# Weight loads in pairs of 1 MB from the 33rd item on, in a decoder layer on 8 cores

## The chip, the cores and the metric

The kernel runs as one program on all 8 NeuronCores of one Trainium2 chip. Each core computes 128 of the 1,024 tokens and streams all of the weights for itself. The metric is the device time of the slowest core in microseconds (us). The median before is 397.81 us over 2 runs (397.02 and 398.6).

## The reference

One layer with `D_MODEL` 1024, `SEQ` 1024, `BATCH` 1, `DEPTH` 1, `D_FF` 2816, all in float32. `mod` is a product of the SiLU of one condition vector with a 1024 x 9216 matrix.

```python
cond = jax.nn.silu(c)
mod = (cond @ w_ada[l] + b_ada[l])[:, None, :]
sh1, sc1, g1, sh2, sc2, g2, sh3, sc3, g3 = jnp.split(mod, N_MOD, axis=-1)
h = x * (1 + sc1) + sh1
x = layer_norm(DN_ALPHA * x + 0.5 * (1 + g1) * swiglu(h, ffn1_w_gate_up[l], ffn1_w_down[l]), ln1_g[l], ln1_b[l])
h = x * (1 + sc2) + sh2
proj = h @ w_in[l]
q, k, v, u, b_gate, c_gate = jnp.split(proj, split_at, axis=-1)
...
attn_out = sliding_window_sink_attention(q, k, v, attn_sinks[l])
conv_out = short_gated_conv(u, b_gate, c_gate, conv_w[l])
mix = jnp.concatenate([attn_out, conv_out], axis=-1) @ w_out[l]
x = layer_norm(DN_ALPHA * x + (1 + g2) * mix, ln2_g[l], ln2_b[l])
h = x * (1 + sc3) + sh3
x = layer_norm(DN_ALPHA * x + 0.5 * (1 + g3) * swiglu(h, ffn2_w_gate_up[l], ffn2_w_down[l]), ln3_g[l], ln3_b[l])
```

The sliding window is 128 tokens, so a core needs its own 128 tokens (`OWN`) and the 128 before them (`HALO`) up to the keys and values, and only its own after that.

## The kernel before

**Items.** All weights lie in HBM as 230 items of 128 partitions x 1024 float32 (512 KB), in the order in which they are loaded (`STREAM`). This text numbers them by their place there: #0 to #229. 158 are pieces of the matrices, 72 are units of `w_ada` (128 columns of it with the full depth of 1024 along the free axis). Every item goes into one of 16 slots of the buffer `raw` (`RAW_SLOTS`).

**Who reads a slot.** A piece of the two feed-forward blocks (FFN1, FFN2) is split into two float32r numbers: ScalarE writes `w_hi` (L934), then VectorE writes the rest `w_lo` (L1184), both into 12 further slots; TensorE makes three products from them (L516 to L518). The raw slot is free when `w_lo` is written (semaphore `piece_lo`). A unit is multiplied with the condition and summed by VectorE (L1190), and its slot is free after that (`unit_summed`). The 26 pieces of the mixer (q, kv, b, u, c, out) are read by TensorE directly from `raw` (L531, L775, L882); their slots are free after the last product (`first_pieces_of_a_product_used`, `q_done`, `kv_done`, `b_done`, `uc_done`, `out_projected`).

**Which slot.** `raw_slots()` walks through `STREAM` and gives each item the slot whose present item is expected to end first: for the most part by place in `STREAM`, and for the 52 items #116 to #167 by a list written by hand, `MIXER_ENDS`.

**The order of the loads.** SyncE (SP) issues every load, in the order of `STREAM`, on one queue: it waits until the slot's former item has been used, and issues the next. A load that waits holds up all that are behind it. Each slot has its own semaphore for the landing.

**The stages.** #0 to #31 are the first sixteen units and the first sixteen gate/up pieces, at the start. #32 on are the rest of FFN1 with units between them (to about #115), then those of the mixer stage (#116 to #167, with the first pieces of FFN2 and units among them), then FFN2 and at the end the last units: #224 to #229 are units of the last gate, #220 and #221 too.

**VectorE's order in the mixer.** It is written by hand. After the halo's normalisation: the sum of #133, `w_lo` of #134 and #135, the sums of #140 and #141 (`sum_units(LATE[8:10])`), the rotation of the halo's keys (`rope_k(HALO)`, L1480 to L1483), the row `residual(1, 0)`, the sum of #142 (`sum_units(LATE[10:11])`), and then the softmax of the heads, two at a time (`softmax_max`, L1512, which takes TensorE's scores of L789). TensorE transposes those keys (L757), multiplies the last b pieces (L531), makes the first scores, then `conv_inputs(0)` (L775), then the second scores (L789), for which it waits until the first two softmax masks have been applied; then further `conv_inputs`, the values and the out projection (L882). VectorE then sums five units, writes `w_lo` of four pieces, #160 to #163, and normalises (L1286 and on), and FFN2 begins (L516).

**The end.** VectorE sums #227 and #228, takes the last product (L1273), sums #229, and from these the last gate's columns, the last residual and the last normalisation follow.

Of the kernel before, what the change touches and what calls it, by code (L numbers as in the profile page):

```python
# [21 lines left out]
P = 128  # L22
# [38 lines left out]
PIECE = 1024  # L61
# [34 lines left out]
def gate_piece(c, i, block=0):  # L96
    return (FFN2_0 if block else 0) + PER_CHUNK * c + i
# [158 lines left out]
def raw_slots():  # L256


    mixer = {n: AT[MIXER[0]] + i for i, n in enumerate(MIXER_ENDS)}
    held, slot, before = [None] * RAW_SLOTS, {}, {}  # L260
    for n in STREAM:
        s = min(range(RAW_SLOTS), key=lambda j: -1 if held[j] is None else mixer.get(held[j], AT[held[j]]))
        slot[n], before[n], held[s] = s, held[s], n
    return slot, before


# [1 line left out]


def raw_count(n):  # L270
    return sum(RAW_SLOT[m] == RAW_SLOT[n] for m in STREAM[:AT[n] + 1])

# [14 lines left out]
def build(nc, t, out):  # L289
    with ExitStack() as ctx:  # L290
# [3 lines left out]
        def sem(name):  # L294
            return ctx.enter_context(nc.semaphore(name))
# [34 lines left out]
        def raw_place(n):  # L330
            return raw[:, RAW_SLOT[n], :]
# [132 lines left out]

        def wait_loaded(eng, n):

            eng.wait_ge(s_raw[RAW_SLOT[n]], 16 * raw_count(n))

        def wait_lo(eng, n):

# [9 lines left out]

        @block.sync
        def _(sp):
            def load(n):

                before = RAW_BEFORE[n]
                if before is None:
                    pass
                elif before >= N_PIECES:
                    sp.wait_ge(s_unit, UNIT_COUNT[before])
                elif before in SPLIT_AT:  # L490
                    wait_lo(sp, before)
                else:
                    wait_released(sp, before)
                sp.dma_start(raw_place(n), t["weights"][AT[n]]).then_inc(s_raw[RAW_SLOT[n]], 16)  # L494

            sp.dma_start(cond_in, t["cond"][:, :]).then_inc(s_crow, 16)
            sp.dma_start(x[OWN][:], t["x"][OWN]).then_inc(s_x, 16)
            sp.dma_start(x[HALO][:], t["x"][HALO]).then_inc(s_x, 16)
            rows_at = AT[gate_piece(FIRST + 2, 0)]
            for n in STREAM[:rows_at]:  # L500
                load(n)
            sp.dma_start(mask[:], t["mask"][:, :]).then_inc(s_mask, 16)
            sp.wait_ge(s_h, KT)
# [1116 lines left out]
def weight_items(w1, d1, w_in, w_out, w2, d2, w_ada):  # L1620
# [77 lines left out]
```

## Time and profile before

| | us |
|---|---|
| median of the runs before | 397.81 |
| the profiled execution | 398.24 |
| its span on the slowest core (core 4) | 396.4 |
| spans of the 8 cores | 394.1 to 396.4 |
| TensorE busy | 363.3 |
| VectorE busy | 331.6 |
| ScalarE busy | 190.6 |

What the profiled execution takes beyond its span is 1.8 us. TensorE's matmuls overlap, so that its busy time says when it had work and not how well it used it. In the rows below PE is TensorE, PEld its weight load, DVE is VectorE, ACT is ScalarE and SPq is SyncE's queue of DMA issues. L numbers are lines of the kernel before.

### The profile page before, as it was taken

To read this page: it belongs to the slowest core of one execution; us is meant where nothing else is said; L and a number is where in the kernel's file an instruction comes from. 1 tells how busy PE (TensorE), PEld (TensorE's weight loads), DVE (VectorE), ACT (ScalarE), POOL (GpSimd) and SP (SyncE) were. 2 spreads that over 40 slices of the span, in tenths; PEclk is the share of its full clock that TensorE was granted. 3 is DMA by queue.
4 is the path that set the end of the run, shared out by engine and by line. 5 is a ranking of instruction groups with operands and counts; after the bars stand their busy time and mean duration, and the time that the engine had idled before them with its cause. 6 is when DMAs were issued, how large, how long until landed. Compare 5 with 4: busy or idle time off the path is not lost.

```text
span 396.4 us, 4823 instructions; the slowest of 8 cores (394.1 to 396.4 us)
## 1 busy us (share of the span) xinstructions
PE 363.3 (92%) x1652; PEld 283.5 (72%) x1652; DVE 331.6 (84%) x570; ACT 190.6 (48%) x284; POOL 0.2 (0%) x4
## 2 busy tenths in 40 slices
PE   3379897999999999999899999999998999999990
PEld 1358775778888888888687576884576888888780
DVE  0688998699879998988767967979899999999966
ACT  2344437564344444454304264424197687887220
POOL 0000000000000000000000000000000000000000
PEclk9999999999999999999999999999999999999996
DMA  6999999999999999999999998999999999999901
GB/s 163 336 338 341 336 306 348 334 345 309 328 345 336 330 308 346 335 342 308 336 339 336 328 293 273 318 329 303 339 346 343 331 301 350 342 346 293 348 6 53
DMA packets 34322, 122.80 MB, mean 310 GB/s; under 512 B 3949, under 2 KB 4333, under 8 KB 34298
## 3 DMA queue, kind: packets, MB, share of 16 engines
q1 hardware_dynamic: 33866, 122.36, 93.7%
q8 instruction: 13, 0.21, 0.2%
q10 hardware_dynamic: 432, 0.14, 0.2%
q14 instruction: 11, 0.09, 0.1%
HBM read 121.96 MB, written 0.52 MB: 309 GB/s over the span
## 4 chain that ended last, share of the span: by engine, by line
PE 71%; DMA 10%; DVE 9%; SPq 4%; ACT 3%; issue 2%; DVEq 0%; ACTq 0%
PE banks L516 18%; PE banks L518 17%; PE banks L517 17%; DMA raw<-weights_dram 10%; PE banks L531 5%; SPq L494 4%; DVE w_lo L1184 4%; PE banks L775 4%; PE banks L882 4%; ACT w_hi L934 2%; PE banks L598 2%; DVE raw L1190 1%; PE banks L566 1%; PE banks L571 1%; PE banks L807 1%
## 5 line engine op out<-in xcount | busy, mean ns | idle before, releaser
L1184 DVE TENSOR_TENSOR w_lo<-raw,w_hi 128x1024 fp32r<-128x1024 f32 x132 | 156.0, 1221 | 12.7 <-ACT w_hi L934 11.9
L934 ACT ACTIVATE w_hi<-raw 128x1024 fp32r<-128x1024 f32 x132 | 133.9, 1055 | 29.8 <-DMA raw<-weights_dram 22.0
L516 PE MATMUL banks<-w_hi,h_hi_lo 128*128 128x512 f32 x264 | 106.8, 404 | 12.7 <-DVE w_lo L1184 11.8
L518 PE MATMUL banks<-w_hi,h_hi_lo 128*128 128x512 f32 x264 | 104.1, 394 | 0.0
L517 PE MATMUL banks<-w_lo,h_hi_lo 128*128 128x512 f32 x264 | 104.0, 394 | 0.0
L1190 DVE SCALAR_TENSOR_TENSOR raw<-raw,cond_row 128x1024 f32<-128x1024 f32 x72 | 86.7, 1219 | 13.5 <-DMA raw<-weights_dram 13.1
L516 PEld LDWEIGHTS banks<-w_hi,h_hi_lo 128*128 128x128 f32 x264 | 50.2, 190 | 25.2 <-issue 13.5
L518 PEld LDWEIGHTS banks<-w_hi,h_hi_lo 128*128 128x128 f32 x264 | 50.2, 190 | 11.0
L517 PEld LDWEIGHTS banks<-w_lo,h_hi_lo 128*128 128x128 f32 x264 | 50.4, 191 | 9.8
L516 PE MATMUL banks<-w_hi,a_hi 128*128 128x512 f32 x132 | 53.4, 404 | 2.1 <-DVE a_lo L1277 1.6
L518 PE MATMUL banks<-w_hi,a_lo 128*128 128x512 f32 x132 | 51.6, 391 | 0.0
L517 PE MATMUL banks<-w_lo,a_hi 128*128 128x512 f32 x132 | 51.5, 390 | 0.0
L940 ACT ACTIVATE sg<-banks 128x256 f32<-128x256 f32 x33 | 12.7, 384 | 56.7 <-PE banks L518 56.7
L516 PEld LDWEIGHTS banks<-w_hi,a_hi 128*128 128x128 f32 x132 | 24.8, 188 | 8.2 <-DVE a_lo L1277 2.4
L518 PEld LDWEIGHTS banks<-w_hi,a_lo 128*128 128x128 f32 x132 | 24.8, 188 | 5.4
L517 PEld LDWEIGHTS banks<-w_lo,a_hi 128*128 128x128 f32 x132 | 24.8, 188 | 4.9 <-issue 0.2
L946 ACT ACTIVATE a_hi<-banks 128x256 fp32r<-128x256 f32 x33 | 12.6, 382 | 30.4 <-PE banks L598 24.8
L1273 DVE TENSOR_TENSOR prod<-sg,banks 128x256 f32<-128x256 f32 x33 | 13.7, 417 | 12.0 <-ACT sg L940 12.0
L1277 DVE TENSOR_TENSOR a_lo<-banks,a_hi 128x256 fp32r<-128x256 f32 x33 | 13.9, 421 | 7.7 <-ACT a_hi L946 7.2
L531 PE MATMUL banks<-raw,h_own 128*128 128x512 f32 (+1 forms) x48 | 18.1, 523 | 0.0
L952 ACT ACTIVATE h_hi_lo<-gate_row,affine 128x256 fp32r<-128x256 f32 x8 | 4.8, 601 | 24.5 <-DVE affine L1209 24.5
L775 PE MATMUL banks<-h_own,raw 128*128 128x130 f32 x128 | 15.4, 278 | 0.0
(149 smaller groups left out, 243.9 us busy)
## 6 DMA issues: line engine op xcount, KB each, us to landing
raw<-weights_dram SPq DMA_DIRECT2D x230, 512.0 KB, 17.8
x_own<-x_dram SPq DMA_DIRECT2D x1, 512.0 KB, 5.5
x_halo<-x_dram SPq DMA_DIRECT2D x1, 512.0 KB, 8.7
out_dram<-x_own SPq DMA_DIRECT2D x2, 256.0 KB, 2.1
mask<-mask_dram SPq DMA_DIRECT2D x1, 128.0 KB, 17.7
cols<-cols_dram ACTq DMA_DIRECT2D x1, 70.0 KB, 6.6
ident<-ident_dram ACTq DMA_DIRECT2D x1, 64.0 KB, 2.2
gate_row<-rows_dram SPq DMA_DIRECT2D x1, 48.0 KB
```

What stands on the lines that cost most here:

```text
L494: sp.dma_start(raw_place(n), t["weights"][AT[n]]).then_inc(s_raw[RAW_SLOT[n]], 16)
L516: pe.matmul(ps, st_hi, mv_hi, start=first, stop=False)
L517: pe.matmul(ps, st_hi, mv_lo, start=False, stop=False)
L518: return pe.matmul(ps, st_lo, mv_hi, start=False, stop=last)
L531: return pe.matmul(ps, mixer_h(tile, k), w_raw, start=k == 0, stop=k == KT - 1)
L775: mm = pe.matmul(bank[6 + i % 2][:, 2 * P * m:2 * P * m + P + 2], w_raw[:, k % 4, at], h_own[:, k, :], start=k == 0, stop=k == KT - 1)
L882: return pe.matmul(out_banks[i], a, raw_place(OUT_P + k)[:, HALF * i:HALF * (i + 1)], start=k == OUT_ORDER[0], stop=k == OUT_ORDER[-1])
L934: act.activation(w_hi[:, i % SPLIT_SLOTS, :], raw_place(n), ACT.Copy).then_inc(s_hi, 1)
L1184: dve.tensor_tensor(w_lo[:, s, :], raw_place(n), w_hi[:, s, :].bitcast(F32), ALU.subtract).then_inc(s_lo, 1)
L1190: dve.scalar_tensor_tensor(raw_place(n), raw_place(n), 1.0, cond_row[:], ALU.mult, ALU.mult, accum_out=sums[:, u:u + 1]).then_inc(s_unit, 1)
L1273: dve.tensor_tensor(prod[:, p % 2, :], sg[:, p % 2, :], gu_bank(p)[:, CHUNK:], ALU.mult).then_inc(s_prod, 1)
L1277: dve.tensor_tensor(a_lo[:, p % 2], prodT_bank(p), a_hi[:, p % 2].bitcast(F32), ALU.subtract).then_inc(s_alo, 1)
```

## The change

From #32 on, two neighbours of `STREAM` are loaded by one DMA of 1 MB: 99 pairs (#32 and #33, #34 and #35, ..., #228 and #229). In HBM the two items of a pair now lie next to each other in each partition, so that a partition reads 8 KB in one piece. In `raw` a pair goes into two neighbouring slots, an even one and the next, so the 16 slots are 8 slot pairs; `raw_slots()` takes the slot pair whose later item is expected to end first. SyncE waits for the former items of both slots. Both items of a pair have one semaphore for their landing (`two_items_loaded0` to `7`). The first 32 loads are as before. Nothing changes in the order of any compute engine.

```diff
+SINGLE = 2 * GU * FIRST
+LOADS = [(n,) for n in STREAM[:SINGLE]] + [tuple(STREAM[i:i + 2]) for i in range(SINGLE, len(STREAM), 2)]
...
-    for n in STREAM:
-        s = min(range(RAW_SLOTS), key=lambda j: -1 if held[j] is None else mixer.get(held[j], AT[held[j]]))
-        slot[n], before[n], held[s] = s, held[s], n
+
+    def ends(j):
+        return -1 if held[j] is None else mixer.get(held[j], AT[held[j]])
+    for load in LOADS:
+        w = len(load)
+        s = w * min(range(RAW_SLOTS // w), key=lambda j: max(ends(w * j + i) for i in range(w)))
+        for i, n in enumerate(load):
+            slot[n], before[n], held[s + i] = s + i, held[s + i], n
...
-            eng.wait_ge(s_raw[RAW_SLOT[n]], 16 * raw_count(n))
+            eng.wait_ge(s_raw[RAW_SLOT[n]] if AT[n] < SINGLE else s_pair[RAW_SLOT[n] // 2], 16 * raw_count(n))
...
-                sp.dma_start(raw_place(n), t["weights"][AT[n]]).then_inc(s_raw[RAW_SLOT[n]], 16)
+
+            def load(items):
+
+                for n in items:
+                    wait_free(n)
+                n, at = items[0], AT[items[0]]
+                if len(items) == 1:
+                    sp.dma_start(raw_place(n), t["weights"][P * at:P * at + P]).then_inc(s_raw[RAW_SLOT[n]], 16)
+                else:
+                    sp.dma_start(raw[:, RAW_SLOT[n]:RAW_SLOT[n] + 2, :].rearrange("p s n -> p (s n)"),
+                                 t["weights"][P * at:P * at + 2 * P].rearrange("(p s) n -> p (s n)", s=2)
+                                 ).then_inc(s_pair[RAW_SLOT[n] // 2], 16)
...
+    return np.concatenate([np.stack([items[n] for n in load], 1).reshape(len(load) * P, PIECE) for load in LOADS], 0)
```

SyncE's queue in the mixer stage of the kernel before, the loads #131 to #145; what stands in brackets is what must have ended in the slot first (`piece_lo`: a split piece, `unit_summed`: a unit, the others: pieces that TensorE reads directly):

```order
L494 DMA raw<-weights_dram 128x1024 [waits piece_lo]
L494 DMA raw<-weights_dram 128x1024 [waits unit_summed] x5
L494 DMA raw<-weights_dram 128x1024 [waits piece_lo] x2
L494 DMA raw<-weights_dram 128x1024 [waits first_pieces_of_a_product_used] x3
L494 DMA raw<-weights_dram 128x1024 [waits q_done]
L494 DMA raw<-weights_dram 128x1024 [waits unit_summed]
L494 DMA raw<-weights_dram 128x1024 [waits piece_lo] x2
```

And the same place of the changed kernel, the pairs #132 and #133 up to #146 and #147:

```order
L517 DMA raw<-weights_dram 128x2048 [waits unit_summed]
L517 DMA raw<-weights_dram 128x2048 [waits piece_lo,unit_summed]
L517 DMA raw<-weights_dram 128x2048 [waits first_pieces_of_a_product_used]
L517 DMA raw<-weights_dram 128x2048 [waits q_done,first_pieces_of_a_product_used]
L517 DMA raw<-weights_dram 128x2048 [waits piece_lo]
L517 DMA raw<-weights_dram 128x2048 [waits unit_summed]
L517 DMA raw<-weights_dram 128x2048 [waits first_pieces_of_a_product_used,unit_summed]
L517 DMA raw<-weights_dram 128x2048 [waits unit_summed,kv_done]
```

Before, the loads of #140 and #141 waited for two q products and that of #142 for the end of q (the last of the three `first_pieces_of_a_product_used` is #141's, `q_done` is #142's). Now the pair #140 and #141 goes into slot pair 7 and waits for `w_lo` of #134 and #135 (the fifth row), and the next pair, #142 and #143, goes into the same slot pair 7 and waits for the sums of #140 and #141 (the sixth row).

VectorE's order at that place before:

```order
L1190 SCALAR_TENSOR_TENSOR raw,sums<-raw,cond_row 128x1024 [waits item_loaded9,rope_done]
L1184 TENSOR_TENSOR w_lo<-raw,w_hi 128x1024 [waits piece_hi] x2
L1535 COPY h_own<-gate_row 128x8x2 [waits mixer_h_ready]
L1190 SCALAR_TENSOR_TENSOR raw,sums<-raw,cond_row 128x1024 [waits item_loaded5]
L1190 SCALAR_TENSOR_TENSOR raw,sums<-raw,cond_row 128x1024 [waits item_loaded6]
...
L1322 TENSOR_TENSOR x_own<-x_own,banks_5 128x512 [waits ln_row_spread,rope_done]
L1190 SCALAR_TENSOR_TENSOR raw,sums<-raw,cond_row 128x1024 [waits item_loaded7]
```

And in the changed kernel, with its own line numbers (L1215 is the sum, L1209 is `w_lo`):

```order
L1215 SCALAR_TENSOR_TENSOR raw,sums<-raw,cond_row 128x1024 [waits two_items_loaded4,rope_done]
L1209 TENSOR_TENSOR w_lo<-raw,w_hi 128x1024 [waits piece_hi] x2
L1560 COPY h_own<-gate_row 128x8x2 [waits mixer_h_ready]
L1215 SCALAR_TENSOR_TENSOR raw,sums<-raw,cond_row 128x1024 [waits two_items_loaded7] x2
...
L1347 TENSOR_TENSOR x_own<-x_own,banks4_5 128x512 [waits ln_row_spread,rope_done]
L1215 SCALAR_TENSOR_TENSOR raw,sums<-raw,cond_row 128x1024 [waits two_items_loaded7]
```

Nothing has moved in VectorE's order; its three sums waited for three slots of their own, and now all wait for slot pair 7, which must be loaded twice in this stretch.

## Rows read from the trace of the kernel before

**Rows 1.** The page: span; busy time by engine; DMA rate by slice; chain that ended last

```profile
span 396.4 us, 4823 instructions; the slowest of 8 cores (394.1 to 396.4 us)
...
PE 363.3 (92%) x1652; PEld 283.5 (72%) x1652; DVE 331.6 (84%) x570; ACT 190.6 (48%) x284; POOL 0.2 (0%) x4
...
GB/s 163 336 338 341 336 306 348 334 345 309 328 345 336 330 308 346 335 342 308 336 339 336 328 293 273 318 329 303 339 346 343 331 301 350 342 346 293 348 6 53
...
PE 71%; DMA 10%; DVE 9%; SPq 4%; ACT 3%; issue 2%; DVEq 0%; ACTq 0%
```

**Rows 2.** Windows, core 4: busy us of each engine, clock, DMA share, GB/s

```profile
64.00:80.00 16.00, 14.72 (x67) 11.49 (x68) 11.72 (x18) 10.46 (x16) 0.00 (x0) 1.00 1.00 343
80.00:220.00 140.00, 138.49 (x625) 112.08 (x624) 119.49 (x207) 62.12 (x92) 0.00 (x0) 1.00 1.00 332
...
235.00:240.00 5.00, 4.98 (x24) 3.83 (x22) 4.26 (x6) 2.52 (x4) 0.00 (x0) 1.00 0.65 229
...
300.00:377.00 77.00, 75.44 (x338) 60.92 (x337) 72.97 (x83) 53.45 (x67) 0.00 (x0) 1.00 1.00 330
```

**Rows 3.** Timeline of ScalarE: start, us, line, operation

```profile
64.01 1.06 ACT L934 ACTIVATE w_hi<-raw 128x1024 fp32r<-128x1024 f32 x1
65.18 0.38 ACT L946 ACTIVATE a_hi<-banks 128x256 fp32r<-128x256 f32 x1
```

**Rows 4.** Timeline of TensorE at the last FFN1 pieces

```profile
189.67 0.50 PE L516 MATMUL banks<-w_hi,h_hi_lo 128*128 128x512 f32 x1 [0.55 <-DVE w_lo L1184]
```

**Rows 5.** Loads by line in 223.7 to 224.0: the issue of #140

```profile
L494 SPq DMA_DIRECT2D raw<-weights_dram x1: 430/430/430, 223.6 to 223.6; - x1
```

**Rows 6.** Loads by line in 237.0 to 237.2: #144, us to landing

```profile
L494 SPq DMA_DIRECT2D raw<-weights_dram x1: 328/328/328, 237.0 to 237.0; - x1
...
DMA to landing us min/median/max: 4.1/4.1/4.1
```

**Rows 7.** Loads by line in 359.55 to 359.8: #229, us to landing

```profile
L494 SPq DMA_DIRECT2D raw<-weights_dram x1: 1546/1546/1546, 359.6 to 359.6; - x1
...
DMA to landing us min/median/max: 18.1/18.1/18.1
```

**Rows 8.** Timeline of VectorE in the mixer stage

```profile
235.74 2.36 DVE L1184 TENSOR_TENSOR w_lo<-raw,w_hi 128x1024 fp32r<-128x1024 f32 x2 [2.95 <-ACT w_hi L934]
...
238.09 1.22 DVE L1190 SCALAR_TENSOR_TENSOR raw<-raw,cond_row 128x1024 f32<-128x1024 f32 x1
...
240.78 0.19 DVE L1483 TENSOR_TENSOR mixer_rows<-mixer_rows 128x32 f32<-128x32 f32 x1
...
241.61 1.22 DVE L1190 SCALAR_TENSOR_TENSOR raw<-raw,cond_row 128x1024 f32<-128x1024 f32 x1
...
244.93 0.69 DVE L1512 SCALAR_TENSOR_TENSOR mixer_rows<-banks,mask 128x512 f32<-128x512 f32 x1 [2.10 <-PE banks L789]
...
246.65 0.69 DVE L1512 SCALAR_TENSOR_TENSOR mixer_rows<-banks,mask 128x512 f32<-128x512 f32 x1
```

**Rows 9.** Timeline of TensorE in the mixer stage

```profile
241.82 0.27 PE L757 MATMUL banks<-ident,mixer_rows 128*128 128x128 f32 x1
...
249.01 1.13 PE L789 MATMUL banks<-mixer_rows 64*128 64x256 f32 x8
```

**Rows 10.** Timeline of VectorE before the second normalisation

```profile
273.70 4.63 DVE L1184 TENSOR_TENSOR w_lo<-raw,w_hi 128x1024 fp32r<-128x1024 f32 x4
...
278.70 0.70 DVE L1286 TENSOR_TENSOR banks<-banks,gate_row 128x512 f32<-128x512 f32 x1 [0.37 <-PE banks L882]
```

**Rows 11.** Timeline of VectorE at the end

```profile
378.57 1.22 DVE L1190 SCALAR_TENSOR_TENSOR raw<-raw,cond_row 128x1024 f32<-128x1024 f32 x1
...
379.86 0.42 DVE L1273 TENSOR_TENSOR prod<-sg,banks 128x256 f32<-128x256 f32 x1
```

**Rows 12.** Windows, core 5, where TensorE idled: busy us, clock

```profile
44.00:47.50 3.50, 1.17 (x5) 1.01 (x6) 2.96 (x4) 3.40 (x4) 0.00 (x0) 1.00 1.00 322
47.50:51.00 3.50, 3.50 (x11) 2.72 (x10) 3.50 (x5) 0.49 (x1) 0.00 (x0) 0.52 0.99 303
```

More of the change, by code:

```diff
@@ L209 @@
 AT = {n: i for i, n in enumerate(STREAM)}
+SINGLE = 2 * GU * FIRST
+LOADS = [(n,) for n in STREAM[:SINGLE]] + [tuple(STREAM[i:i + 2]) for i in range(SINGLE, len(STREAM), 2)]
+assert len(LOADS[-1]) == 2
 UNIT_COUNT = {n: i + 1 for i, n in enumerate([n for n in STREAM if n >= N_PIECES])}
@@ L270, in raw_count @@
 def raw_count(n):
-    return sum(RAW_SLOT[m] == RAW_SLOT[n] for m in STREAM[:AT[n] + 1])
+    if AT[n] < SINGLE:
+        return sum(RAW_SLOT[m] == RAW_SLOT[n] for m in STREAM[:AT[n] + 1])
+    return sum(RAW_SLOT[load[0]] // 2 == RAW_SLOT[n] // 2 for load in LOADS[SINGLE:] if AT[load[0]] <= AT[n])
 COL_BADA = 0
@@ L397, in build @@
         s_raw = [sem(f"item_loaded{i}") for i in range(RAW_SLOTS)]
+        s_pair = [sem(f"two_items_loaded{i}") for i in range(RAW_SLOTS // 2)]
         s_hi = sem("piece_hi")
@@ L482, in _, with wait_free @@
         def _(sp):
-            def load(n):
+            def wait_free(n):
                 before = RAW_BEFORE[n]
@@ L498, in _ @@
             sp.dma_start(x[HALO][:], t["x"][HALO]).then_inc(s_x, 16)
-            rows_at = AT[gate_piece(FIRST + 2, 0)]
-            for n in STREAM[:rows_at]:
-                load(n)
+            rows_at = SINGLE + (AT[gate_piece(FIRST + 2, 0)] - SINGLE) // 2
+            for items in LOADS[:rows_at]:
+                load(items)
             sp.dma_start(mask[:], t["mask"][:, :]).then_inc(s_mask, 16)
@@ L504, in _ @@
             sp.dma_start(rows_raw, t["rows"][:, :]).then_inc(s_rowsin, 16)
-            for n in STREAM[rows_at:]:
-                load(n)
+            for items in LOADS[rows_at:]:
+                load(items)
             for i in range(2):
@@ L1641, in weight_items @@
     ada = [w_ada.T.reshape(N_UNITS, P, D)]
-    return np.concatenate(ffn(w1, d1) + mixer + ffn(w2, d2) + ada, 0)[STREAM]
+    items = np.concatenate(ffn(w1, d1) + mixer + ffn(w2, d2) + ada, 0)
+    return np.concatenate([np.stack([items[n] for n in load], 1).reshape(len(load) * P, PIECE) for load in LOADS], 0)
 def kernel(x, c, positions, w_ada, b_ada, ffn1_w_gate_up, ffn1_w_down, ln1_g, ln1_b, w_in, conv_w, attn_sinks, w_out,
```

## The prediction, made before the changed kernel ran

> **What bounds the kernel now.** I read the page first [rows 1]. TensorE has work for 363.3 of 396.4 us, and the chain that ended last is TensorE for 71%; the DMA has 10% of it. The windows say where each of the two is full [rows 2]. From 80 to 220 us TensorE is busy 138.49 of 140 us, and the load stream is full too (share 1.00, 332 GB/s); from 300 to 377 us the same holds (75.44 of 77 us, 330 GB/s). So two streams run side by side, and TensorE sets the pace as long as the loads keep up. What TensorE can win from faster loads is its idle time: 1.3 us from 64 to 80, 1.5 from 80 to 220, 1.6 from 300 to 377, some 4 us in all, and not all of that waits for a load. No gain above 2% (8 us) can come from there. The question is what later loads cost.
>
> The loads have a weak place, the mixer stage: from 235 to 240 us the stream is busy only 65% (229 GB/s) [rows 2], since the slots come free late. The end is close as well: the last load, #229, is issued at 359.6 and lands 18.1 us later, at 377.7 [rows 7]; the unit before it (#228) is summed at 378.57 and the last product follows at 379.86 [rows 11]. A stream that ends more than about 1 us later moves the end of the kernel.
>
> **Part 1: both items land together.** The first of a pair lands with the second, 0.5 MB or some 1.6 us later than alone. Where TensorE is ahead of nothing, this shows. The first pair, #32 and #33, is such a place: ScalarE takes #32 at 64.01 and the activation behind it at 65.18 [rows 3]; with the pair, #32 comes at most 1.6 us later. VectorE has small gaps around there, so I take 0.4 us, bounds 0 and 1.6. The other is the end of FFN1: TensorE waits 0.55 us at 189.67 for `w_lo` of #109 [rows 4]. #109 and #111, the last late ones, are second in their pairs, so they land as before. Price 0. Elsewhere `w_lo` is ready several us before TensorE takes the piece.
>
> **Part 2: slots free in pairs.** This is the main term. In the mixer stage #140 was issued at 223.6 [rows 5]. Now #140 and #141 wait for slot pair 7, until `w_lo` of #134 and #135 is written. That is the end of the row at 235.74: 238.10 [rows 8]. Then the load must run while the queue is empty. The trace has no load of 1 MB, and none with nothing ahead. The nearest row is #144, 0.5 MB with two loads ahead: 4.1 us [rows 6]. A second half adds 1.6 us, which gives 5.7; without the loads ahead it is less, at least the pure transfer of 1 MB at 332 GB/s, 3.2 us. I take 4.9, with bounds 3.2 and 5.7, nearer to the row than to the floor.
>
> - VectorE's sum of #140 was at 238.09. Now it starts at 238.1 + 4.9 = 243.0: 4.9 us later. Behind it in VectorE's order stand the sum of #141, the keys' rotation and the row `residual(1, 0)`. The rotation ended at 240.78 + 0.19 = 240.97, now at 245.9. TensorE took these keys at 241.82 [rows 9], so it stands still for 4.1 us.
> - The two sums end at 243.0 + 2.3 = 245.3. Only then may #142 and #143 be issued, into the same slot pair 7, again on an empty queue: they land at 250.2. The sum of #142 stood at 241.61 and is now 8.6 us late; it ends at 251.5 instead of before VectorE's wait of 2.10 us that ended at 244.93. The softmax is 6.6 us late: the second mask, whose row ended at 246.65 + 0.69 = 247.34, ends at 253.9. TensorE would reach the second scores at 249.01 + 4.1 = 253.1 and waits until 253.9. So TensorE is 4.9 us late.
> - TensorE's clock. On core 5 TensorE was busy 1.17 of 3.5 us, and in the next 3.5 us the granted clock was 0.52, that is the lower of its two levels (1.2 GHz) [rows 12]. A stop of 4.1 us may do the same. Matmuls for 3.5 us at half speed lose 1.7 us, of which 0.8 us lie in the wait at 253.1. Price 0.9, bounds 0 and 1.7.
> - TensorE is then 5.8 us late for the out projection. #160 to #163 must also be there for VectorE's `w_lo`, which ended at 273.70 + 4.63 = 278.33, 0.37 us ahead of TensorE's half [rows 10]. Ten pairs after #142 (at 3.12 us each, below) #162 and #163 land at 281.4; ScalarE's two copies and the last `w_lo` bring 284.8, and the normalisation stood at 278.70: 6.1 us late, level with TensorE's 5.8. The softmax's later steps and five sums lie in the same delay.
>
> **Part 3: the stream afterwards.** From 250.2 on the queue is full again and 43 more pairs follow until #229. Their interval decides. The windows give 332 and 330 GB/s, that is 3.16 to 3.18 us per MB. The slices of the page reach 350 GB/s (3.00 us) and fall to 301 (3.48), but as a mean over 130 us I take 318 GB/s (3.30) as the upper bound. Pieces of 8 KB and half as many end marks may save a little; the trace has no row for it. I take 3.12, 1 to 2% under the mean, with bounds 3.00 and 3.30. Then the last pair lands at 250.2 + 43 x 3.12 = 384.4. VectorE needs #228 there, which it had at 378.57: 5.8 us late, and the product and all behind it follow. At 3.17 it would be 7.9 us, at 3.00 TensorE's 5.8 us would be left.
>
> The Trainium skill, HBM Reference (Specifications), gives about 358 GB/s to a core when both cores of a pair stream; the rows stand at 330 to 332, so the trace agrees that the stream runs close to such a share. By that page the interval could not fall under 2.93 us (an estimate from its figure).
>
> **The sum.** TensorE's path and the stream both give 5.8 us; the 0.4 us of part 1 shift both: 6.2 us. The profiled execution took 398.24 us (span 396.4 and 1.8 around it), which becomes 404.4. It stands 0.4 us over the median, so for the median I forecast 397.8 + 6.2 = **404.0 us**, 1.6% more. A measurement tells about 2% (8 us) from no change here.
>
> **Rivals.**
>
> 1. *Slower by more than 2%: the stream does not get faster, and its late end decides.* With 3.17 us per pair the last pair is 7.9 us late and, with 0.4 from part 1, the time is 406.1. The point from which it decides is 3.16 us per pair at a load time of 4.9; a load time of 5.7 alone adds 1.6 us (it counts twice). With 3.30 FFN1 would run late too (32 pairs until the wait at 189.67, 0.13 each, some 4 us) and the end would be 13 us late: 415. For it: both windows show 3.16 to 3.18. Against it: fewer, larger pieces. Chance 0.33 (0.26 for the first form, 0.07 for worse).
> 2. *Larger pieces run clearly faster, 3.00 us.* Then the end is free, the waits in FFN1 and at 64 us vanish (about 1.5 us) and the mixer's stop stays: 397.8 + 5.8 - 1.5 = 402.1. For it: single slices of 346 to 350 GB/s. Against it: those are the best of 40. Chance 0.20.
> 3. *Not slower: the mixer's two stops cost nothing.* If a load on an empty queue takes only 3.2 us, VectorE is 3.2 us late, TensorE 2.4 us, the second stop ends at 246.8 and the masks are 3.2 us late, which is within TensorE's delay. With 3.00 us per pair and the 1.5 us of rival 2 the time is 397.8 + 2.4 - 1.5 = 398.7. Chance 0.07. A gain of over 2% would need TensorE to have less work; chance 0.01.
>
> The Trainium skill speaks for rivals 2 and 3. DMA: Bandwidth & Descriptors (Rules for kernel authors) asks for at least 1 MiB per DMA for the best bandwidth, since a DMA has a fixed cost of about 2 us. By that rule larger loads are quicker per byte. That fixed cost would show only where the queue is empty, which no full window of the trace does; there the loads ahead cover it.
>
> **How the numbers follow.** The forecast of 404.0 (402.5 to 405.8) has 0.39, rival 1 0.33, rival 2 0.20, rival 3 0.07 and a gain 0.01. The range from 400.5 to 408.5 leaves out rival 3 and most of a stream slower than 3.22, together less than 0.2. Slower by over 2% means above 405.8: 0.33. Faster by over 2%: 0.01, rounded up to 0.02. Within 2%: 0.65.
>
> **What would show it.** Right: VectorE waits for `raw` in the mixer stage twice, some 5 and 4 us, where it waited for no load before; TensorE has a gap of about 4 us before the transposition of the halo's keys, perhaps with the lower clock behind it; SyncE's longest wait is for `w_lo` or a sum near 238 and 245; the last load lands about 7 us later; 80 to 220 us looks as before. Wrong: GB/s in the full windows far from 336 (1 MB in 3.12 us) in either direction; a load on an empty queue far from 4.9 us; TensorE gaps in FFN1 that were not there.

## The result, and the profile after

The changed kernel is slower: the ratio to the kernel before is **1.0295** (95% interval 1.0266 to 1.0325), some 11.7 us. Its executions gave 423.48 us as a median, from 410.05 to 448.91, against 399.12 for the kernel before beside it; in part of them, as in the profiled one, some cores (6 and 7 there) ran at a lower clock, as they do with the kernel before too (424 to 429 us beside e10_fill_short, e11_fill_again and e7_third, below), so the ratio is made from those at 410.05 to 411.55 us. Run once more beside other kernels (e0_again, below), it gave 1.0304. The forecast was 404.0 us, 1.6% more, with 408.5 as the upper end.

First the spans of the cores in the profiled execution:

```profile
core 4: 407.4 us, clock 0.967
core 5: 403.9 us, clock 0.966
core 6: 415.8 us, clock 0.933
core 7: 417.6 us, clock 0.920
```

The page of the profile is that of core 7; everything below is read on core 4 (396.4 us before, 407.4 now, 11.0 us more), on which nearly all rows of before were taken, and on its neighbour, core 5.

The windows of core 4, as in [rows 2]: busy time of PE, PEld, DVE, ACT and POOL, granted clock, DMA share, GB/s.

```profile
80.00:220.00 140.00, 138.47 (x625) 111.81 (x624) 119.51 (x208) 61.08 (x91) 0.00 (x0) 1.00 0.97 331
235.00:240.00 5.00, 4.98 (x24) 3.83 (x23) 2.45 (x3) 2.16 (x5) 0.00 (x0) 1.00 0.04 7
240.00:244.00 4.00, 1.36 (x4) 0.29 (x2) 0.00 (x0) 0.00 (x0) 0.00 (x0) 1.00 0.74 258
244.00:248.00 4.00, 0.98 (x2) 0.61 (x3) 3.53 (x9) 0.28 (x1) 0.00 (x0) 0.50 0.00 0
248.00:252.00 4.00, 4.00 (x13) 1.46 (x11) 0.00 (x0) 1.04 (x2) 0.00 (x0) 0.65 0.83 272
...
290.00:294.00 4.00, 3.62 (x16) 2.65 (x15) 3.79 (x9) 0.00 (x0) 0.00 (x0) 1.00 1.00 338
294.00:298.00 4.00, 1.20 (x8) 0.83 (x8) 3.51 (x14) 1.90 (x4) 0.00 (x0) 1.00 1.00 348
298.00:302.00 4.00, 3.78 (x10) 3.00 (x11) 3.84 (x9) 3.97 (x7) 0.00 (x0) 0.57 1.02 330
...
312.00:385.00 73.00, 71.91 (x321) 58.10 (x320) 69.34 (x77) 52.32 (x65) 0.00 (x0) 1.00 1.00 342
```

FFN1 (80 to 220) is as before for TensorE: 138.47 us against 138.49. The loss is in two places. From 240 to 248 TensorE works 2.34 of 8 us and no load moves for 4 us, with the clock at 0.50, the lower of its two levels (1.2 GHz), behind it. Before, it had worked all of these 8 us at a clock of 1.00. Then from 294 to 298 it works 1.20 of 4 us, and the clock is 0.57 in the next window. In the full window of FFN2 the stream is faster than before, 342 GB/s against 330.

The waits in the mixer stage, first VectorE's and then TensorE's (232 to 302 and 232 to 312 us, core 4: line, releaser, us in total, times, longest):

```profile
DVE raw L1215 <- DMA raw<-weights_dram: 12.2, 2, 6.5
```

```profile
PE banks L782 <- DVE mixer_rows L1508: 5.7, 1, 5.7
PE banks L582 <- DVE x_own L1276: 2.5, 1, 2.5
...
PE banks L814 <- DVE mixer_rows L1537: 0.8, 1, 0.8
```

VectorE waits for a load twice, 6.5 and 5.65 us, where it had waited for none. TensorE waits 5.7 us for the halo's keys, 0.8 us for the first masks and 2.5 us for the second normalisation, for which it had waited 0.4 us. What held up the two loads is in SyncE's waits (225 to 262 us, core 4):

```profile
SPq L485 <- DVE w_lo L1209: 10.7, 1, 10.7
...
SPq L503 <- DVE raw L1215: 8.6, 1, 8.6
```

The first is the wait of #140/#141 for `w_lo` of #134 and #135, the second that of #142/#143 for the sums of #140 and #141.

The timeline of VectorE (answers to [rows 8]) and of TensorE ([rows 9]): start, us, line, operation, idle time before.

```profile
244.08 1.23 DVE L1215 SCALAR_TENSOR_TENSOR raw<-raw,cond_row 128x1024 f32<-128x1024 f32 x1 [6.53 <-DMA raw<-weights_dram]
...
246.77 0.19 DVE L1508 TENSOR_TENSOR mixer_rows<-mixer_rows 128x32 f32<-128x32 f32 x1
...
253.33 1.23 DVE L1215 SCALAR_TENSOR_TENSOR raw<-raw,cond_row 128x1024 f32<-128x1024 f32 x1 [5.65 <-DMA raw<-weights_dram]
...
254.48 0.69 DVE L1537 SCALAR_TENSOR_TENSOR mixer_rows<-banks,mask 128x512 f32<-128x512 f32 x1
```

```profile
239.38 1.98 PE L556 MATMUL banks<-raw,h_own 128*128 128x512 f32 x4
247.02 0.47 PE L782 MATMUL banks<-ident,mixer_rows 128*128 128x128 f32 x1 [5.66 <-DVE mixer_rows L1508]
247.29 3.62 PE L556 MATMUL banks<-raw,h_own 128*128 128x512 f32 x4
250.84 1.14 PE L814 MATMUL banks<-mixer_rows 64*128 64x256 f32 x8
...
252.32 3.85 PE L800 MATMUL banks<-h_own,raw 128*128 128x130 f32 x32
```

The four 512-column matmuls of L556 take 1.98 us ahead of the stop and 3.62 behind it: these rows show the lower clock's price. Last, the operations ahead of the second normalisation (ScalarE, VectorE as in [rows 10], TensorE):

```profile
282.93 2.00 ACT L959 ACTIVATE w_hi<-raw 128x1024 fp32r<-128x1024 f32 x2 [7.71 <-DMA raw<-weights_dram]
285.85 2.00 ACT L959 ACTIVATE w_hi<-raw 128x1024 fp32r<-128x1024 f32 x2 [0.92 <-DMA raw<-weights_dram]
```

```profile
286.94 2.36 DVE L1209 TENSOR_TENSOR w_lo<-raw,w_hi 128x1024 fp32r<-128x1024 f32 x2 [0.56 <-ACT w_hi L959]
289.21 0.69 DVE L1311 TENSOR_TENSOR banks<-banks,gate_row 128x512 f32<-128x512 f32 x1
```

```profile
296.08 1.20 PE L582 MATMUL banks<-ident,x_own 128*128 128x128 f32 x8 [2.46 <-DVE x_own L1276]
```

ScalarE waits for #160 to #163 until they land, at 282.9 and 285.8 us; VectorE's `w_lo` follows, and the sum for the normalisation starts at 289.21, 10.5 us later than before, where the forecast had 6.1.

What TensorE's lateness is made of, on core 4 (each part is by how much the lateness grew there, the lateness being the start of an operation after less that of the same operation before; the row ahead of the stop started at 239.38 where it had started at 240.00):

| part | forecast | measured |
|---|---|---|
| ahead of the stop | 0.4 | -0.6 |
| stop ahead of the halo's keys (they started at 247.02 instead of 241.82, 5.2 late after 0.6 early) | 4.1 | 5.8 |
| lower clock behind it, until the convolution inputs | 0.9 | 1.9 |
| first masks late | 0.8 | 0.8 |
| second normalisation later than TensorE | 0 | 2.1 |
| lower clock at FFN2's start | 0 | 1.6 |
| from there to the end | 0 | -0.6 |
| sum | 6.2 | 11.0 |

### The profile page after: what moved, and what is told of

Read it like the earlier page. It is cut to its first block, busy times and chain, and to the rows that moved or that the text cites. A ratio compares the mean times of both kernels' runs of the same rounds, so it can differ in the third digit from the quotient of the medians.

```text
span 417.6 us, 4823 instructions; the slowest of 8 cores (403.9 to 417.6 us)
## 1 busy us (share of the span) xinstructions
PE 379.9 (91%) x1652; PEld 297.0 (71%) x1652; DVE 331.9 (79%) x570; ACT 189.5 (45%) x284; POOL 0.2 (0%) x4
## 4 chain that ended last, share of the span: by engine, by line
PE 66%; DMA 14%; DVE 10%; SPq 5%; issue 2%; ACT 2%; DVEq 0%; ACTq 0%
PE banks L541 19%; PE banks L543 19%; PE banks L542 19%; DMA raw<-weights_dram 14%; SPq L515 4%; PE banks L800 3%; PE banks L556 2%; DVE raw L1215 2%; DVE w_lo L1209 2%; PE banks L623 2%; ACT w_hi L959 1%; DVE x_own L1312 1%; DVE banks L1311 1%; ACT gate_row L992 1%; PE banks L591 1%
## 5 line engine op out<-in xcount | busy, mean ns | idle before, releaser
L1209 DVE TENSOR_TENSOR w_lo<-raw,w_hi 128x1024 fp32r<-128x1024 f32 x132 | 155.9, 1221 | 18.2 <-ACT w_hi L959 18.2
L541 PE MATMUL banks<-w_hi,h_hi_lo 128*128 128x512 f32 x264 | 110.4, 418 | 12.4 <-DVE w_lo L1209 12.1
L543 PE MATMUL banks<-w_hi,h_hi_lo 128*128 128x512 f32 x264 | 107.4, 407 | 0.0
L542 PE MATMUL banks<-w_lo,h_hi_lo 128*128 128x512 f32 x264 | 107.4, 407 | 0.0
L1215 DVE SCALAR_TENSOR_TENSOR raw<-raw,cond_row 128x1024 f32<-128x1024 f32 x72 | 86.8, 1220 | 23.9 <-DMA raw<-weights_dram 23.5
L541 PEld LDWEIGHTS banks<-w_hi,h_hi_lo 128*128 128x128 f32 x264 | 52.8, 200 | 25.1 <-issue 12.9
L543 PEld LDWEIGHTS banks<-w_hi,h_hi_lo 128*128 128x128 f32 x264 | 52.7, 200 | 11.2
L542 PEld LDWEIGHTS banks<-w_lo,h_hi_lo 128*128 128x128 f32 x264 | 53.0, 201 | 9.9
L541 PE MATMUL banks<-w_hi,a_hi 128*128 128x512 f32 x132 | 55.2, 418 | 0.8 <-issue 0.8
L543 PE MATMUL banks<-w_hi,a_lo 128*128 128x512 f32 x132 | 53.5, 405 | 0.0
L542 PE MATMUL banks<-w_lo,a_hi 128*128 128x512 f32 x132 | 53.4, 405 | 0.0
L542 PEld LDWEIGHTS banks<-w_lo,a_hi 128*128 128x128 f32 x132 | 26.2, 198 | 5.1 <-issue 0.2
L556 PE MATMUL banks<-raw,h_own 128*128 128x512 f32 (+1 forms) x48 | 19.9, 562 | 0.0
L623 PE MATMUL banks<-ident,prod 128*128 128x128 f32 x66 | 13.3, 285 | 2.5 <-DVE prod L1298 1.3
```

The source lines that it names most:

```text
L541: pe.matmul(ps, st_hi, mv_hi, start=first, stop=False)
L542: pe.matmul(ps, st_hi, mv_lo, start=False, stop=False)
L543: return pe.matmul(ps, st_lo, mv_hi, start=False, stop=last)
L556: return pe.matmul(ps, mixer_h(tile, k), w_raw, start=k == 0, stop=k == KT - 1)
L623: mm = pe.transpose(prodT_bank(p)[:, f, :], prod[:, p % 2, P * f:P * f + P], ident[:])
L1209: dve.tensor_tensor(w_lo[:, s, :], raw_place(n), w_hi[:, s, :].bitcast(F32), ALU.subtract).then_inc(s_lo, 1)
```

## The experiments

Theory A, formed on this trace: the two waits for slot pair 7 make the loss, by two load times on an empty queue and the two falls of the clock that follow; the form of the load does not matter for it. The rivals are named in each expectation.

### The form of the load

**e1_two_loads.** Same slots and waits, two loads of 4 KB pieces:

```diff
-            eng.wait_ge(s_raw[RAW_SLOT[n]] if AT[n] < SINGLE else s_pair[RAW_SLOT[n] // 2], 16 * raw_count(n))
...
+                eng.wait_ge(s_pair[RAW_SLOT[n] // 2], 32 * raw_count(n))
...
+                    both = t["weights"][P * at:P * at + 2 * P].rearrange("(p s) n -> p s n", s=2)
+                    for i in range(2):
+                        sp.dma_start(raw[:, RAW_SLOT[n] + i, :], both[:, i, :]).then_inc(s_pair[RAW_SLOT[n] // 2], 16)
```

> The changed kernel, but each pair is fetched by two loads of 0.5 MB in pieces of 4 KB instead of one of 1 MB in pieces of 8 KB. The slots, the waits ahead of a load (both slots free before either load is issued) and the common signal (nobody takes an item before both are there) stay. Theory A (the slots that come free in pairs make the loss, the form of the load does not): time and gaps as in the changed kernel, 1.025 to 1.032 of before (409 to 411.5 us against 398.5 to 399); TensorE stops for about 5 us ahead of the transposition of the halo's keys, the pair #140/#141 again takes about 6 us from issue to landing. Theory B (a load of 1 MB on an empty queue is slow of itself): the pair lands some 1.2 us sooner after its issue, twice, and the time is 406 to 408 us. By the forecast's part 3, FFN1's stream goes back from 3.12 to about 3.2 us per MB, so #111 lands near 188 us instead of 184.8 on core 0.

Measured: 424.76 us at the least, ratio 1.0699 (1.0662 to 1.0735). Neither theory expected this. The loss began in FFN1: on core 0 #111 landed at 195.8 us instead of 184.8, and the halves of a pair landed far apart (#60 at 108.9, #61 at 115.0, behind #62 at 112.4). Each load took every second 4 KB of the source. That was a second change, beside the one meant.

**e5_apart and e6_4kb.** The items lie one behind the other in HBM; two loads of 0.5 MB, or one load of two pieces of 4 KB per partition:

```diff
# e5_apart
+                    for i in range(2):
+                        sp.dma_start(raw[:, RAW_SLOT[n] + i, :], t["weights"][P * (at + i):P * (at + i) + P]
+                                     ).then_inc(s_pair[RAW_SLOT[n] // 2], 16)
# e6_4kb
+                    sp.dma_start(raw[:, RAW_SLOT[n]:RAW_SLOT[n] + 2, :],
+                                 t["weights"][P * at:P * at + 2 * P].rearrange("(s p) n -> p s n", s=2)
...
# both
-    return np.concatenate([np.stack([items[n] for n in load], 1).reshape(len(load) * P, PIECE) for load in LOADS], 0)
+    return np.concatenate([np.stack([items[n] for n in load], 0).reshape(len(load) * P, PIECE) for load in LOADS], 0)
```

> As e1_two_loads (two loads of 0.5 MB in 4 KB pieces per pair, same slots and joint waits), but the two items of a pair lie one behind the other in HBM, each in one piece of 512 KB, instead of interleaved by 4 KB. In e1_two_loads the two halves of a pair landed 3 to 6 us apart, the later half behind the next pair's first, and FFN1's stream needed 3.64 us per MB from #33 to #71. Theory A1 (the interleaved source made e1 slow): halves land about 1.6 us apart, FFN1 at 3.15 to 3.25 us per MB, and the time is that of the changed kernel, 409 to 412 us (1.025 to 1.032 of before). Theory A2 (pieces of 4 KB with joint signals are slow of themselves, and the 8 KB piece is what gave 3.12): FFN1 stays above 3.4 us per MB and the time above 417 us.

> The changed kernel with one load of 1 MB per pair, but its two items lie one behind the other in HBM, so each partition gets two pieces of 4 KB instead of one of 8 KB. Against the changed kernel this changes the size of the piece alone, against e5_apart the number of loads alone. If the size of the piece gave the stream its 3.12 us per MB in FFN1, it is 3.18 to 3.25 here and #111 lands at 187 to 189 us on core 0 (184.8 in the changed kernel); if the size of the load did, it stays at 3.10 to 3.14. The time is that of the changed kernel in both cases, 409 to 412 us, since TensorE's stops do not depend on it.

Measured: e5_apart 1.0327 (1.0277 to 1.0376); e6_4kb 409.97 us at the least, and the comparison gave no ratio. Both have the time of the changed kernel (e6_4kb by one execution alone), so theory A1 holds and the interleaved source had made e1 slow. The stream itself, as us per MB, mean of the 8 cores, worked out from the landings of #41 and #111 (35 pairs) and of #171 and #219 (24 pairs):

| kernel | pieces | loads | FFN1 | FFN2 |
|---|---|---|---|---|
| before | 4 KB | 0.5 MB | 3.20 | 3.18 |
| changed | 8 KB | 1 MB | 3.13 | 3.08 |
| e6_4kb | 4 KB | 1 MB | 3.21 | 3.19 |
| e5_apart | 4 KB | 0.5 MB | 3.20 | 3.15 |
| e1_two_loads | 4 KB, every second | 0.5 MB | 3.32 | 3.28 |

The piece of 8 KB in HBM gives the 2% (3.13 against 3.21 us with the load's size, its slots and its place in `raw` unchanged); the size of the load gives nothing that shows in FFN1 (3.20 and 3.21), and in FFN2 the smaller loads are, if anything, a little faster (3.15 against 3.19).

### The slots

**e2_mixer_single.** The 52 mixer items one by one, pairs elsewhere:

```diff
+ALONE = range(AT[MIXER[0]], AT[MIXER[-1]] + 1)
...
+    step = 1 if at < SINGLE or at in ALONE else 2
+    LOADS.append(tuple(STREAM[at:at + step]))
```

> The changed kernel, but the 52 items of the mixer stage (#116 to #167 of the stream) are loaded one by one into single slots as before; the pairs of 1 MB stay ahead of them in FFN1 and behind them in FFN2. Theory A: no stop in the mixer stage, so all but the first pair's 0.5 us is given back: 398 to 400 us, 0.997 to 1.004 of before. Theory B (the form of the load costs): FFN2's and FFN1's pairs keep a part of the loss, 402 us or more. Theory C (faster stream helps where nothing stops it): under 397 us.

Measured: 398.7 us, ratio 1.0006 (0.9991 to 1.0020). The whole loss is gone; VectorE waits for no load in the mixer stage. And the faster stream of FFN1 and FFN2 brings nothing. B and C fall, and the loss lies in the mixer's pairs; that it is the two waits for slot pair 7 is for the next two experiments to show.

**e3_places.** All pairs, but to the slot pairs that were really free first:

```diff
+PLACE = {..., 134: 2, 136: 7, 138: 3, 140: 0, 142: 5, 144: 2, 146: 6, ...}
...
-        s = w * min(range(RAW_SLOTS // w), key=...)
+        s = w * PLACE.get(AT[load[0]], min(range(RAW_SLOTS // w), key=...))
```

> The changed kernel with all its pairs, but each pair from #128 to #179 goes to the slot pair whose two slots were free first by the times that the trace of before shows, instead of by the table of ends. #140/#141 then waits for slots that were free at 233.9 instead of 238.1, and #142/#143 for 237.3, no longer for the sum of #140. Theory A: the first stop of TensorE falls from 5.3 to some 1 to 2 us (233.9 + 6.2 = 240.1 against the sum's 238.1), the second wait of VectorE for a load is about 0 to 2 us, the units #160 to #163 come 2 to 4 us late: 401 to 404.5 us, 1.006 to 1.015. Theory B (pairs cost wherever they are, the chain through slot pair 7 is not the point): 408 us or more.

Measured: 400.15 us, ratio 1.0043 (1.0027 to 1.0060): 10 of the 11.7 us come back by a table of 26 numbers, more than the 401 to 404.5 us that were expected. On core 4 the keys are transposed without a stop:

```profile
238.54 1.99 PE L559 MATMUL banks<-raw,h_own 128*128 128x512 f32 x4
240.36 0.27 PE L785 MATMUL banks<-ident,mixer_rows 128*128 128x128 f32 x1
240.47 1.88 PE L559 MATMUL banks<-raw,h_own 128*128 128x512 f32 x4
```

On core 7, the slowest, the waits of VectorE and TensorE that are left (232 to 302 and 232 to 312 us) are short:

```profile
DVE raw L1218 <- DMA raw<-weights_dram: 1.9, 2, 1.2
```

```profile
PE banks L585 <- DVE x_own L1279: 1.0, 1, 1.0
...
PE banks L785 <- DVE mixer_rows L1511: 0.4, 1, 0.4
```

**e7_no_chain and e7_again.** Only the second wait undone, by places for the 19 pairs from #142 to #178: `142: 0, 144: 5, 146: 6, 148: 7, ...` in the same table, #140/#141 kept in slot pair 7.

> The changed kernel, but only the second of the two waits is undone: #140/#141 stays in slot pair 7 and waits as before, #142/#143 and the pairs behind it go to other slot pairs that are free by then. Theory A (two separate costs): TensorE's first stop stays (4 to 5.5 us, clock 0.50 behind it), TensorE is still 6.5 to 8 us late at the out projection, but the stream is some 5 us earlier, so the units #160 to #163 are there in time, the idle time ahead of FFN2 falls from 1 to 3 us back to 0.4, the lower clock behind it is gone, and the time is 405.5 to 407.5 us (1.017 to 1.022 of before). Theory B (the first wait alone makes the loss): 409 us or more.

> e7_no_chain once more, beside e8_fill: 1.017 to 1.022 of before by theory A; the cores whose 1 MB takes over 6 us should be 10 to 11 us late at the out projection, the others 5 to 8, with no idle time over 0.6 us ahead of FFN2 on any of them.

Measured: e7_no_chain 406.46 us at the least (1.0225, 1.0108 to 1.0342), e7_again 408.41 us, 1.0221 (1.0195 to 1.0247). Of the 11.7 us some 2.9 belong to the second wait (1.0295 less 1.0221, of 398; the two intervals do not overlap, 1.0266 and 1.0247 being their nearest ends). No run undid the first wait alone, so that the rest, some 8.8 us, is its share goes by subtraction. The normalisation is no longer late on any core and the clock stays up; on core 0 of e7_again, with 0.39 us for the matmuls that took 0.63 in the changed kernel:

```profile
295.08 1.20 PE L585 MATMUL banks<-ident,x_own 128*128 128x128 f32 x8 [0.38 <-DVE x_own L1279]
...
297.52 0.40 PE L545 MATMUL banks<-w_lo,h_hi_lo 128*128 128x512 f32 x1
```

The time is at the upper end of what was expected, as the first stop grew on half of the cores, to 5.8 to 6.5 us.

### The load time: the neighbour core

**e0_again.** The changed kernel once more.

> The changed kernel itself once more, beside the others on the same chip, so that small differences can be read: 1.027 to 1.032 of before. In each pair of cores (0 and 1, 2 and 3, 4 and 5, 6 and 7) one core should again need over 5.5 us for the 1 MB of #140/#141 and #142/#143 and the other about 4.8, the later one while its neighbour's stream has started again.

Measured: 410.75 us, 1.0304 (1.0265 to 1.0342). The trace of the changed kernel has the two loads on an empty queue on each core. The issue of #140/#141 and of #142/#143 on core 4, then the same on core 5 (the line of the load, and the time to landing):

```profile
L517 SPq DMA_DIRECT2D raw<-weights_dram x1: 328/328/328, 237.5 to 237.5; - x1
...
DMA to landing us min/median/max: 6.5/6.5/6.5
L517 SPq DMA_DIRECT2D raw<-weights_dram x1: 327/327/327, 246.5 to 246.5; - x1
...
DMA to landing us min/median/max: 6.8/6.8/6.8
```

```profile
L517 SPq DMA_DIRECT2D raw<-weights_dram x1: 328/328/328, 237.1 to 237.1; - x1
...
DMA to landing us min/median/max: 4.8/4.8/4.8
L517 SPq DMA_DIRECT2D raw<-weights_dram x1: 328/328/328, 244.4 to 244.4; - x1
...
DMA to landing us min/median/max: 4.9/4.9/4.9
```

All cores of the changed kernel, issue and time to landing of the two loads:

| cores | #140/#141 | #142/#143 |
|---|---|---|
| 0, 1 | 237.2: 6.2; 236.9: 4.8 | 245.8: 6.2; 244.1: 4.8 |
| 2, 3 | 236.9: 5.8; 236.9: 5.2 | 245.2: 6.4; 244.6: 4.8 |
| 4, 5 | 237.5: 6.5; 237.1: 4.8 | 246.5: 6.8; 244.4: 4.9 |
| 6, 7 | 237.3: 4.8; 237.8: 5.7 | 244.5: 4.8; 245.9: 6.6 |

In seven of these eight cases the neighbour that issues first needs 4.8 to 4.9 us and the other 5.7 to 6.8; in the eighth, #140/#141 of cores 2 and 3, the two issue 0.02 us apart and need 5.8 and 5.2. e0_again has the same picture (4.8 to 5.2 against 5.9 to 7.0). Each core's times count from its own first instruction, so which of two issues first is read on two scales that are taken to start together. In e6_4kb core 2 issued #140/#141 at 236.9 and core 3 only 2.7 us later, and both needed 4.8 us: there the first load was over 2.2 us after the second was issued, and nothing followed it for a time. What a core gets while its neighbour stands still is in the windows of the changed kernel, core 4 and then core 5, 246 to 250 us:

```profile
246.00:250.00 4.00, 2.98 (x5) 1.28 (x5) 1.62 (x7) 0.28 (x1) 0.00 (x0) 0.50 0.26 80
```

```profile
246.00:250.00 4.00, 4.00 (x10) 1.81 (x10) 0.75 (x1) 1.20 (x2) 0.00 (x0) 0.50 0.99 408
```

Core 5 runs at 408 GB/s beside 80 on core 4, which issued its load only at 246.5; where both stream (80 to 220 and 312 to 385 us), each has 331 to 342. The Trainium skill, HBM Reference (Specifications), states that a core streaming alone gets about 425 GB/s and each of two about 358; the trace agrees in kind. The order of the issues was not changed by an experiment, so that the neighbour causes the longer time is read from these rows, not tested by itself.

### The clock

**e4_busy.** `BUSY = 30` instead of 20.

> The changed kernel, but the matmuls that TensorE does in its wait for the second normalisation are 30 instead of 20 (at 256 ns each they last 2.6 us longer, and TensorE was idle there for 2.9 us on core 0). Theory A (a part of the loss at FFN2's start is the lower clock after that idle time): the granted clock stays at 1.00 from 292 to 304 us, where it was 0.50 for about 4 us, and TensorE is 1 to 2 us earlier from there to the end: 0.995 to 0.998 of the changed kernel (408 to 409.5 us). Theory B (the clock there costs nothing, since VectorE or a load is later anyway): as the changed kernel, within 0.5 us.

Measured: 408.63 us, 1.0262 (1.0232 to 1.0291), 0.3% under the changed kernel's two ratios, whose intervals overlap with it. The trace is plain: core 3 at the same place in the changed kernel and in e4_busy (292 to 300 us):

```profile
292.00:296.00 4.00, 1.43 (x9) 1.10 (x10) 3.49 (x13) 2.36 (x6) 0.00 (x0) 0.88 1.02 322
296.00:300.00 4.00, 4.00 (x10) 3.13 (x11) 3.93 (x8) 3.97 (x7) 0.00 (x0) 0.50 0.97 330
```

```profile
292.00:296.00 4.00, 3.82 (x17) 2.81 (x15) 3.65 (x14) 0.00 (x0) 0.00 (x0) 1.00 0.99 340
296.00:300.00 4.00, 2.31 (x13) 1.81 (x14) 3.56 (x12) 3.20 (x8) 0.00 (x0) 1.00 0.97 332
```

In the changed kernel TensorE's lateness grew by 0.8 to 2.4 us on every core between FFN2's first piece and #134's; in e4_busy by 0.1 at most. In e0_again, the same kernel as the changed one, it grew on five cores (0.8 to 1.9) and by nothing on cores 1, 6 and 7, so this fall of the clock does not come on every core of every execution.

**e8_fill, e10_fill_short, e11_fill_again, e7_third.** On top of e7_no_chain, matmuls in the first stop:

```diff
+            pe.wait_ge(s_qkTc, 2)
+            for i in range(FILL):
+                pe.matmul(kT_bank[:, TOK[HALO]], ident[:], ident[:], start=True, stop=True)
             turn_k(HALO)
```

> As e7_no_chain (the second wait undone, the first kept), and TensorE does 34 short matmuls of the identity, about 4 us in all, in the time in which it waits for the halo's keys; their result is overwritten by the transposition that follows. Theory A (behind the stop TensorE ran at the lower clock, which made the lateness of 5.3 us one of 8): the granted clock stays 1.00 from 240 to 252 us, the lateness does not grow between the transposition and the first convolution inputs (it grew by 1.5 to 2.9 us on every core of the changed kernel and of e7_no_chain), and the time is 1.5 to 2.5 us under e7_no_chain's. Theory B (the growth there is a wait for something else): it grows as before, and the time is that of e7_no_chain.

> As e8_fill with 17 instead of 34 matmuls of the identity: each took 228 ns, so 34 lasted 7.75 us and overran the stop of 4 to 6.5 us; 17 last 3.9 us. Theory A (the lower clock behind the stop costs 1.6 to 3 us): the growth of the lateness between the transposition and the convolution inputs is 0.0 on the cores whose stop is about 4 us and under 1 on the others (0.0 on all cores of e8_fill, 1.6 to 3.0 in e7_again), and the time is 1.5 to 2.5 us under e7_again's: 1.016 to 1.019 of before, against 1.0221. Theory B (it costs nothing in the time): 1.021 or more.

> e10_fill_short on an undisturbed chip (its first execution had all cores at a clock of 0.86 to 0.92, before it too). Theory A: no growth of the lateness between the transposition and the convolution inputs where the stop is about 4 us, under 1 us elsewhere; 1.5 to 2.5 us under the kernel without the matmuls beside it. Theory B: the same time.

> e7_no_chain beside e11_fill_again: 1.022 of before, growth of the lateness of 1.6 to 3 us on every core behind the stop, granted clock 0.5 to 0.6 there.

e8_fill: 408.2 us, 1.0224 (1.0200 to 1.0248), the time of e7_again, where 1.5 to 2.5 us less had been expected. The clock did what theory A says: on core 1 it is 1.00 in e8_fill (first fence) and 0.62 and 0.53 in e7_again (second), 244 to 252 us:

```profile
244.00:248.00 4.00, 4.00 (x38) 4.00 (x38) 3.35 (x9) 0.00 (x0) 0.00 (x0) 1.00 1.00 289
248.00:252.00 4.00, 4.00 (x25) 2.39 (x23) 0.00 (x0) 1.26 (x3) 0.00 (x0) 1.00 0.98 320
```

```profile
244.00:248.00 4.00, 2.31 (x4) 1.28 (x5) 3.52 (x9) 0.28 (x1) 0.00 (x0) 0.62 1.01 285
248.00:252.00 4.00, 4.00 (x11) 1.47 (x9) 0.37 (x1) 1.88 (x2) 0.00 (x0) 0.53 0.95 299
```

The lateness grew by 0.1 us at most behind the filled stop, on any core, against 1.5 to 2.9 in e7_again. But the 34 matmuls took 7.75 us instead of the 4 that they were meant to last and ran past the keys, so what the clock gave back was spent in them. Of the shorter filling, e10_fill_short took 434.2 to 436.6 us beside 427.3 to 429.2 for the kernel before and has no ratio; the lateness grew by 0.1 at most on seven cores and by 1.7 on core 5. e11_fill_again had 1.0143 (1.0080 to 1.0206) and e7_third 1.0173 (1.0139 to 1.0207), 431.98 against 433.01 us: the sign that theory A expects, but less than the 1.5 to 2.5 us, and with intervals that overlap. The growth behind the stop was 0.1 at most on 7 of 8 cores of e11_fill_again, and 1.7 to 3.0 on 6 of 8 of e7_third. That the lower clock makes 1.5 to 3 us of TensorE's lateness behind the stop is shown; how much of the kernel's time filling would give back is not settled.

### Pairs where the loads bind

**e9_early.** As e2_mixer_single, with pairs from the 17th item on: `at < RAW_SLOTS` in place of `at < SINGLE`.

> As e2_mixer_single (mixer items one by one), with pairs of 1 MB already from the 17th item on instead of the 33rd. The start up to 60 us is bound by the loads (#31 is taken when it lands, at 60.1 us), and pieces of 8 KB gave 3.13 us per MB against 3.20. Theory A (the gain of the stream counts only where loads bind, and it is 2%): 8 pairs earlier by 0.07 us each, against 1.6 us by which the first of a pair lands later: 397.5 to 399.5 us, 0.998 to 1.003 of before. If the joint landing costs more than that where loads bind, 400 us or more.

Measured: 398.85 us, 0.9986 (0.9972 to 1.0001). It is no slower than before and not measurably faster. No version tried beats the kernel before.

## Why the prediction was wrong

Of core 4's 11.0 us, 4.8 more than the forecast, 3.7 come from the second normalisation and the lower clock behind it, both put at nothing; the rest is a longer load and a dearer clock at the first stop (2.7), less what TensorE was early ahead of it and won back at the end (1.6).

**Part 1, both items together: right as a mean.** TensorE reached the stop 0.6 us early on core 4 and 0.5 late on core 0, as a mean of the eight cores 0.4 late. On core 0 #32 landed at 63.3 us instead of 61.7, as the forecast has it; on core 4, whose #32 had come late before, at 63.7 instead of 64.0. The wait for #109's `w_lo` is 0.55 us as in [rows 4].

**Part 2, the place and the chain: right.** #140/#141 went out at 237.5 us (forecast 238.10), VectorE waited for a load twice, TensorE stopped ahead of the halo's keys, the masks were 0.8 us late behind that, and the second load waited for the first one's sums. With neither wait e2 loses nothing and e3 1.7 us, and e7 gives the second its share.

**Part 2, "the load on an empty queue, 4.9 us": the term that failed first.** It measured 4.8 on the core of a pair that issues first, and 6.5 and 6.8 on core 4; its range of 3.2 to 5.7 was too low for core 4. The nearest row, #144 with 4.1 us, was read on core 4 alone. The forecast asked what the load costs a core, and not what the neighbour, which stops and restarts at nearly the same moment, may do to it; of the two the slower one counts for the metric. By the forecast's own rule that the time counts twice, 1.6 and 1.9 us more, less 0.6 for the earlier issue, bring the landing of #142/#143 from 250.2 to 253.1, and the trace has 253.3.

**Part 2, "6.1 us late, level with TensorE's 5.8": failed.** #162/#163 landed at 285.8 instead of 281.4. Of this 3.1 us are the load times; the rest is the interval, 3.25 us per pair over ten pairs in the mixer stage (253.3 to 285.8) instead of 3.12. TensorE's own delay did not grow as much, so the normalisation came 2.1 us behind it. e7, in which only the second wait is gone, has no such gap (0.1 us at most in e7_again), no second fall of the clock, and with 1.0221 a time of 406.6 us, inside the forecast's range.

**Part 2, the clock: right in kind, too small and named for one place only.** 0.9 was taken (bounds 0 to 1.7), 1.9 was measured, and the gap ahead of the normalisation brought a second fall with 1.6 us more. e8 shows the first and e4 the second to be the clock. TensorE's wait for the second normalisation is covered by 20 matmuls whose result nobody uses (`keep_busy`); a delay that outlasts such a cover can cost twice, the wait and the clock.

**Part 3, the stream: right as a mean, and it did not decide.** From 253.3 the last pair landed at 387.4 us: 43 pairs of 3.12 us, as forecast. But VectorE took #229 only 4.0 us later, at 391.35, since TensorE's path was 11 us late and the stream 9.8. Rival 1's mechanism, the late end, is therefore not what made the kernel slower by more than 2%, though that case had 0.33. Rivals 2 and 3 fall: the second for its 3.00 us per pair (3.08 to 3.13 measured), the third for its load time of 3.2 us (4.8 at the least measured). The rule of the Trainium skill, DMA: Bandwidth & Descriptors (Rules for kernel authors), to load at least 1 MiB per DMA was weighed there: with a full queue e6_4kb (loads of 1 MB, 3.21 us per MB in FFN1) and e5_apart (0.5 MB, 3.20) have the same rate, so the trace shows no gain from the larger load; the longer piece is what gave the 2%.

## What to carry to other kernels

When buffers are joined to fetch more at once, look up when the last of each group comes free, by times of a trace and not by a table made for single buffers: two places chosen by such a table cost most of 11.7 us, and the 2% faster stream, alone in e2_mixer_single, brought nothing. Price a transfer on an empty queue by the slower core of each pair of neighbours, and not by one core alone. Where an engine's idle time is covered by filling work, ask for each added wait whether it leaves the cover, for then the clock may be lost as well.

## What the runs showed of the hardware

- The faster stream came from the length of the piece in HBM, 8 KB against 4 KB: 3.13 against 3.20 us per MB in FFN1. Loads of 1 MB in 4 KB pieces had 3.21.
- Two loads that read every second 4 KB of the same stretch needed 3.32 us per MB in FFN1, and the halves of #60/#61 landed 6.1 us apart on core 0; with each load's source in one stretch of 512 KB they needed 3.20.
- A single load of 1 MB on an empty queue landed after 4.8 to 5.2 us when the neighbour issued later and after 5.7 to 7.0 when it issued first (15 of the 16 cases of the changed kernel and e0_again). Two loads of 0.5 MB issued together landed 3.2 and 4.6 us after the first was issued (e5_apart, core 0). By these rows splitting a load of which one half is needed first would bring that half some 1.6 us sooner, an estimate (4.8 less 3.2) that no run tested.
